# Conditioning chunks of segments 3 and 4 multiplied in pairs behind every second weight slot of the first mixer's projections

**Profiler page.** The page is one execution under the profiler, slowest core; times in us unless marked ns, Lnnn a source line. Parts: engine busy times, 40 slices in busy tenths (PEclk is TensorE's granted clock), DMA queues, the critical chain, the costliest instruction groups (busy, mean ns, idle before and its releaser), DMA issues. The chain is left out here.

```text
span 739.5 us, 10775 instructions
## 1 busy us (share of the span) xinstructions
PE 701.4 (95%) x3903; PEld 576.6 (78%) x3903; DVE 530.6 (72%) x998; ACT 373.5 (51%) x696; POOL 89.6 (12%) x175
## 2 busy tenths in 40 slices
PE   3799999998999999999999999889999999999997
PEld 2577778787878888878878887768888888878886
DVE  2346697999788889888786578978668754555544
ACT  2345566577437454444433379677565444444341
POOL 8020212000020111221211100600001000000000
PEclk9999999999999999999999999999999999999999
DMA  8997996032156999997788382601538766554621
GB/s 289 351 367 193 378 362 217 1 115 86 57 201 215 349 325 341 329 336 283 271 332 298 100 220 65 227 1 58 171 93 281 229 188 202 173 171 170 200 85 57
DMA packets 93742, 155.09 MB, mean 210 GB/s; under 512 B 5979, under 2 KB 68064, under 8 KB 93696
## 3 DMA queue, kind: packets, MB, share of 16 engines
q1 hardware_dynamic: 80768, 111.24, 45.6%
q0 software_dynamic: 12928, 43.24, 17.3%
HBM read 151.32 MB, written 1.05 MB: 206 GB/s over the span
## 5 line engine op out<-in xcount | busy, mean ns | idle before, releaser
L757 ACT ACTIVATE w_hi<-raw 128x1024 fp32r<-128x1024 f32 (+3 forms) x198 | 201.5, 1025 | 261.7 <-PE lin L1785 237.9
L1102 DVE TENSOR_TENSOR w_lo<-raw,w_hi 128x1024 fp32r<-128x1024 f32 (+3 forms) x198 | 233.3, 1186 | 117.9 <-ACT w_hi L757 117.5
L1783 PE MATMUL lin<-w_hi,st_hi 128*128 128x512 f32 (+2 forms) x568 | 226.3, 398 | 2.4 <-DVE w_lo L1102 2.0
L1785 PE MATMUL lin<-w_hi,st_lo 128*128 128x512 f32 (+2 forms) x568 | 219.2, 386 | 0.0
L1784 PE MATMUL lin<-w_lo,st_hi 128*128 128x512 f32 (+2 forms) x568 | 218.7, 385 | 0.0
L1783 PEld LDWEIGHTS lin<-w_hi,st_hi 128*128 128x128 f32 x568 | 107.3, 189 | 28.3 <-issue 6.2
L1785 PEld LDWEIGHTS lin<-w_hi,st_lo 128*128 128x128 f32 x568 | 107.3, 189 | 21.2
L1784 PEld LDWEIGHTS lin<-w_lo,st_hi 128*128 128x128 f32 x568 | 107.5, 189 | 19.4 <-issue 0.7
L613 POOL DMA_DIRECT2D ada_ring<-in_ada_w_dram x80 | 42.7, 534 | 378.6 <-DVE acc L1186 293.6
L1186 DVE SCALAR_TENSOR_TENSOR acc<-ada_ring,cond_b,acc 128x1024 f32<-128x1024 f32 x64 | 81.9, 1280 | 3.0 <-DMA ada_ring<-in_ada_w_dram 2.8
L1783 PE MATMUL lin<-w_hi,hid_hi 128*128 128x512 f32 x176 | 70.1, 398 | 0.0
(11 more groups left out here) (259 smaller groups left out, 853.0 us busy)
## 6 DMA issues: line engine op xcount, KB each, us to landing
raw<-in_ffn_w_in_dram SPq DMA_DIRECT2D x88, 512.0 KB, 5.2
ada_ring<-in_ada_w_dram POOLq DMA_DIRECT2D x80, 512.0 KB, 6.1
raw<-in_ffn_w_out_dram SPq DMA_DIRECT2D x22, 1024.0 KB, 5.3
raw<-in_nsa_w_in_dram SPq DMA_DIRECT2D x10, 1024.0 KB, 12.5
ada_first<-in_ada_w_dram SPq DMA_DIRECT2D x8, 1024.0 KB, 13.0
raw<-in_nsa_cmp_w_dram SPq DMA_DIRECT2D x4, 1024.0 KB, 8.5
raw<-in_nsa_w_out_dram SPq DMA_DIRECT2D x4, 1024.0 KB, 9.5
raw<-in_mla_w_out_dram SPq DMA_DIRECT2D x4, 1024.0 KB, 5.1
```

The lines of the kernel that those rows point to most:

```text
L757: nc.scalar.activation(part_of(w_hi, s), raw_part(s), ACT.Copy).then_inc(hi_ready, 1)
L1102: nc.vector.tensor_tensor(part_of(w_lo, s), raw_part(s), part_of(w_hi, s).bitcast(F32), ALU.subtract).then_inc(lo_ready, 1)
L1783: nc.tensor.matmul(bank, a_h, w_h, start=first, stop=False)
L1785: return nc.tensor.matmul(bank, a_l, w_h, start=False, stop=last)
```

**Timings so far.**

- median of 3 runs: 740.5 us
- the 3 runs: 739.49, 740.5, 740.63 us
- span of the profiled execution: 739.5 us
- TensorE matmuls busy: 701.4 us (95%)
- VectorE, ScalarE, GpSimd busy: 530.6, 373.5, 89.6 us
- granted TensorE clock, mean: 0.996 of full

**Task.**

```python
cond = jax.nn.silu(c)
for i in range(DEPTH):
    mod = cond @ ada_w[i] + ada_b[i]
    sh_m, sc_m, g_m, sh_f, sc_f, g_f = [t[:, None, :] for t in jnp.split(mod, 6, axis=-1)]
    hm = _rms(x, norm_mix[i]) * (1.0 + sc_m) + sh_m
    ...
    x = x + g_m * y.astype(x.dtype)
    hf = _rms(x, norm_ffn[i]) * (1.0 + sc_f) + sh_f
    x = x + g_f * _swiglu(hf, ffn_w_in[i], ffn_w_out[i])
```

**Patch.**

`ada_chunk` is called twice behind a slot instead of once, and the four units pass the slots 1 and 3 instead of all four. The number of chunks, their order, their buffers and the rule by which the loads are issued stay.

```diff
                     ins.then_inc(slot_used, 1)
                     if q in chunk_after:
                         ada_chunk()
+                        ada_chunk()
...
-            EACH = range(4)
+            PAIRS = (1, 3)
...
-            unit(U_KVW, KVW0, FOUR, 512, stationary, latent_keys, EACH)
+            unit(U_KVW, KVW0, FOUR, 512, stationary, latent_keys, PAIRS)
...
-            unit(U_QA, QA0, FOUR, 512, stationary, None, EACH)
+            unit(U_QA, QA0, FOUR, 512, stationary, None, PAIRS)
...
-            compress(0, U_CMPK, CMPK0, None, EACH)
+            compress(0, U_CMPK, CMPK0, None, PAIRS)
...
-            unit(U_QB, QB0, FOUR, 512, stationary, None, EACH)
+            unit(U_QB, QB0, FOUR, 512, stationary, None, PAIRS)
```

**Outcome.** Run time stayed within half a per cent, up by 0.25%.

| | before | after |
|---|---|---|
| median of 15 runs each | 740.58 us | 743.5 us |
| lowest and highest | 739.49 to 744.01 | 741.17 to 744.87 |
| span of the profiled execution | 739.5 us | 741.8 us |
| granted TensorE clock, mean over the span | 0.996 | 0.995 |

The ratio after to before is **1.0025, 95% interval 1.0014 to 1.0036**: slower by some 1.9 us. That is small, but the interval does not include 1, and it is more than the 1.5 us that the prediction put down as the same (chance 0.58; slower had 0.32). On the 740.5 of the prediction that is 742.4. The two medians alone are 2.9 apart, and 743.5 is 0.2 above the predicted range; I go by the ratio, since it has an interval. 742.4 lies inside the range and beside the rival in which the clock falls (742.3), not beside the forecast (740.7).

What follows compares the result with a forecast made beforehand. The prediction took TensorE to bound the kernel between 62 and 116 us. Waits of 3.01 us less merges worth 2.79 gave +0.2 us on 740.5, so 740.7 us, range 739.4 to 743.3.

Steps and rivals of the forecast that it cites:

- the same: Outcome within about 0.2%, 1.5 us, of the time before, which a measurement can't tell from no change; chance 0.58.
- the rival in which the clock falls: Behind the wait at c11 the clock halves, costing 1.6 us more: 742.3 us, slower; chance 0.18.
- the forecast: Case with the waits as worked out: +0.2 us, 740.7 us, own range 739.4 to 742.2; chance 0.60.
- What bounds the kernel: Between 62 and 116 us TensorE is always busy and sets the time; a shift at c15 passes to the end.
- What the merging saves: Chunk pairs in the four units save 1.90, 0.66 and 0.23, together 2.8 us, if every chunk has landed in time.
- 0.96 + L behind chunk n: Earliest start of chunk n+3, L being its load's time to landing; pairs leave only 7.09 us, or 4.46 in `U_CMPK`.
- The sum of the waits: TensorE's new waits for chunk loads: 0.47 at c3, 0.37 at c7, 2.10 at c11, 0.07 at c15; together 3.01 us.
- The clock: The 2.1 us pause at c11 lies between 2.35, which halved the clock and cost 1.6 us, and 1.48, which didn't.
- denser work: The c11 pause falls within denser work than the 1.48 us pause at 221 us, where TensorE was partly idle.
- Longer loads: Rival: loads take longer when they go in pairs; 743.2 us halfway to all upper bounds; chance 0.14.
- No wait at all: Rival: every load lands within 3.5 us, so the saving stands whole at 737.7 us; chance 0.08.
- What would show it: Signs: pairs 0.43 apart, period 6.66, c11 wait some 2 us, c15 within a microsecond; wrong if steps behind c11 double.

Runs made afterwards that it cites:

- the kernel with four buffers: Changed kernel's pairs, but the 16 chunks go through four buffers instead of three; 737.85 us, ratio 0.996 to before.
- with fillers: Changed kernel plus eleven idle matmuls, result unread, between c10 and c11 while TensorE waits for c11's load; 740.63 us, ratio 1.0 to before.
- the half-filled kernel: Changed kernel plus five idle matmuls instead of eleven between c10 and c11, leaving a shorter pause; 741.17 us, ratio 0.9995 to before.
- the changed kernel once more: The changed kernel with no edit, given a second profile and more runs; 742.82 us, ratio 1.0018 to before.

**Why the prediction was right and where it was wrong.**

- **What bounds the kernel: right.** TensorE's time in the stretch passes to the end one for one (623.9 and 624.0 us behind it, 623.7 to 624.1 in the kernels with four buffers).
- **What the merging saves: right.** A pair takes 73.46 - 72.46 = 1.00 and a period 72.46 - 65.75 = 6.71 (worked out: 1.00 and 6.66), and the kernel with four buffers gets 2.71 of the 2.79.
- **"0.96 + L behind chunk n": right, the sizes of L off.** c3's load took 5.6 and not the 6.6 that I took from the median of the earlier trace rows, so the wait of 0.47 was none. c7's wait was 0.50 for 0.37. c11's was 2.76 for 2.10: its load took 6.2, and I had put 5.6 between the two loads of the earlier trace rows. The sum of the waits is 3.26 for 3.01, and the change without the clock +0.47 (+0.57 with fillers) for +0.2. That the sum came so close is partly luck, since two waits were put too high and two too low. The mechanism stands, and the kernel that undoes it, with a fourth buffer, has no wait at all.
- **The clock: the step that failed.** The prediction gave the fall behind c11 a chance of 0.18 and left its price out of the forecast; it came in both profiles of the changed kernel. The price itself was right (1.6 from the earlier trace rows; measured 1.60, and 1.44 against the second profile), in part by luck, since the fall in the kernel that pairs in `U_CMPK` alone cost about 2.8. The prediction had the pause at 2.1, but that is counted between starts. As idle time, which is what the earlier trace rows give, it is about 1.9 (2.76 between starts at c11 is 2.55 idle), midway between the 2.35 that cost and the 1.48 that did not, and not nearer to the first. It let "denser work" count against the fall and showed no row for that. Such a row stood in the same trace and was overlooked: at 21.19 us TensorE had waited 2.09 us, and the clock stayed at full level in dense work.

```profile
21.19 1.08 PE L1808 MATMUL tp<-ident,scratch 128*128 128x128 f32 x4 [2.09 <-DVE st_lo L1153]
...
21.00:24.00 3.00, 2.81 (x9) 2.45 (x10) 1.27 (x2) 0.27 (x1) 0.00 (x0) 1.00 1.10 348
```

  So for the pause as it was sized the rows left the fall open. The pause that came was 2.55, because c11's load was put 0.6 too short, and that is longer than the one that had cost: the clock's part failed together with the size of this wait. The range was wide enough to hold 742.4 because this rival was priced in it. The Trainium skill, TensorE: Matmul & The Clock Gate, section on HAM oscillation, has it that a burst behind a wait for DMA begins cold, and tells it of longer waits than these. Both profiles of the changed kernel agree (half clock behind pauses of 2.55 and 2.53 us), and so does the profile of the half-filled kernel (1.77).
- **The rivals.** Longer loads: only in small part. c11's load took 6.2 after and 5.2 before, so of the 2.76 at c11 some 1.7 is the shorter distance (4.46 for 6.54, less the 0.38 to spare) and 1.0 the load. But 6.2 is within the landings of the earlier trace rows, and the same load took 5.9 where `U_CMPK` has single chunks, so the pair there accounts for little of it. No wait at all: no; the loads for c3, c7 and c11, each the first of its pair, took 5.6, 6.6 and 6.2, and only that for c15 was quicker, 4.3. The estimate of 3.2 us that the prediction took from the Trainium skill, DMA: Bandwidth & Descriptors, section on the anatomy of a SWDGE transfer, is about half of what the first three took.
- **What would show it.** The pairs and the period came as written, and the wait at c11 came, 2.55 for some 2 us. One sign of being wrong came, matmul steps behind c11 nearly doubled, and one thing that would have shown the prediction right did not: c15, which started at 115.03 before, starts 0.43 behind 116.78, 2.2 later and not within a microsecond. The shift at c15 is nearly the shift of the end (741.8 - 739.5 = 2.3). c15 before:

```profile
115.03 0.64 PE L1908 MATMUL sc<-ada_ring,cond_b 128*32 128x256 f32 x8
```

**What to carry to other kernels.**

Work that is grouped to save changes of kind also shortens the distance between using a buffer and needing it again (here from 10.56 to 7.09 us, and from 6.54 to 4.46 where the slots are short): ahead of such a change, compare that distance with the landing time plus the issue, stage by stage, and group first where the stage is long or the ring is deep (here, in the stretch itself, one buffer more turned +2.2 us into -2.7, and groups of four then gave -4.2). And price a wait of TensorE that is close to one behind which the profile shows the half clock as the wait plus that clock; look at every pause of the trace for that, not at two. A few fillers in the pause are a cheap test of which part of a loss is which.

**What the runs showed of the hardware that was not expected.**

- **The early fall goes with a longer pause.** The half clock at 36 to 41 us, ahead of anything that the change touches, is in four of the ten profiles: before, after and the two kernels that pair in some units. The pause ahead of it is not the same in all. It was 2.35 us before, 2.51, 2.58 and 3.00 in the other three, and 1.23 to 2.00 in the six without the fall. Two of those, the kernel with eleven fillers (with its clock) and the one with four buffers and single chunks:

```profile
36.52 0.63 PE L1808 MATMUL tp<-ident,scratch 128*128 128x128 f32 x4 [1.80 <-DVE st_lo L1153]
...
36.00:41.00 5.00, 4.48 (x26) 3.96 (x27) 2.41 (x7) 0.59 (x1) 0.00 (x0) 1.00 1.05 397
...
36.42 0.63 PE L1828 MATMUL tp<-ident,scratch 128*128 128x128 f32 x4 [2.00 <-DVE st_lo L1173]
```

  The stretch starts at 57.71 with the fillers and at 59.15 before, 1.4 us earlier, though the pause ends within 0.11 us of the same time. The code up to there is the same in both, so two single spans can differ by that much without any reason in the code; a stretch between two landmarks doesn't have the fault. What makes the early pause longer in one execution than in another stays open.
- **The length of a pause alone does not decide.** From 20 us on, the ten profiles have eight pauses of TensorE of 2.35 us and more, at 21, 36 and about 102 us, and the half clock followed every one. Of the fifteen from 1.70 to 2.09 it followed three: the 1.77 of the half-filled kernel, and two of 1.74 near 468 us (the changed kernel once more) and near 462 us (four chunks in a row). It did not follow 2.00 at 36 us, nor 2.09 at 21 us in any of nine profiles. None of the shorter ones was followed by it.
- **One fall has no fixed length:** some 3.5 us after, and some 6 us behind c11 in the kernel that pairs in `U_CMPK` alone, behind pauses of 2.55 and 2.63 us.
